# A two-layer streaming encoder: branch B's gate stays in PSUM, v's statistics go to GpSimd, and the first two tiles' blocks, x and stores come in another order

## The chip, the cores and the metric

The kernel runs on the 8 cores of one Trainium2 chip. Each core has two prompt sequences of 2,048 tokens and 64 sample tokens of its own; the weights are the same for all, and the cores exchange nothing. The metric is the device time of the slowest core in microseconds, median of several runs.

## The reference, cut to what matters

Two layers; each computes, with D = 1,024 (`reference.py`):

```
h = rmsnorm(x);  proj = h @ w_in                       # 13 column groups of 1024
A: y_a = a_b * dwconv3(a_c * a_x) * silu(a_z)
B: glu = b_in[:1024] * sigmoid(b_in[1024:])
   y_b = silu(layernorm(dwconv31(glu) + bias)) * silu(b_z)
C: y_c = gelu(c_u) * (W_s layernorm(gelu(c_v)) + b_s) * silu(c_z)
m = sum_k sigmoid(g_k + gate_b_k) * (y_k @ w_branch_k)
x = x + m @ w_out
```

After the second layer comes a last rmsnorm. The last rows of the conv inputs and the normalised v of the sample tokens are outputs too.

## The kernel before, in words

A core's tokens are cut into nine tiles of 384 to 512 columns (channels lie on the partitions), and the tiles go through both layers: 18 items, `n` = 0 to 17. Weights come in blocks of 128 x 4096 (four 128-column tiles; 34 blocks a layer) through a ring of four slots, `wring`. In DRAM they are float32 (`wblk`, 2.1 MB a block); a block's first loads are raw loads, issued on GpSimd's queue (POOL), which cast to bfloat16 on the way. After a chosen use (`store_no`) the bfloat16 block is stored from its slot to the internal tensor `wall`, and later loads read `wall` through SyncE's queue (SP). Blocks B1, V, A and UZ are stored at their first use, M, O and B2 at the first to third. 46 half blocks of layer 1 are converted DRAM to DRAM.

Nothing of the order is left to the hardware: a scheduler (`Sched`) writes one in-order stream per engine from estimated costs. `S.free[e]` is when engine `e` is free by the estimate, `S.est` when a resource is. PE's work is written out by the `ph_*` generators; after each group of 8 matmuls `tick` runs what was put off with `later(n, ...)`, tops up the ring (`ring_pump`) and advances the side chains (norm, v statistics, layernorm `lnb`, x loads), each step when its inputs are there by the estimate. Branch B's 31-tap convolution fills gaps: for half of the channels DVE accumulates in PSUM (`dve_chain`, started only when five of the eight PSUM banks are free), for the others ACT multiplies and POOL adds (`pacc`, `prod`).

`emit_load` (L427) issues a load. A raw load beyond the first four is written into POOL's stream as soon as the slot is free, by the estimate, at the time when POOL or PE is (L443). `wload` (L448) is called where PE takes up a block, and there queues the block's store on SP. A slot is free again when PE has read it and its store, if any, has landed.

The first two tiles go together through B1 (`ph_B1two`, L970): all four B1 blocks for tile 0, then the same four for tile 1, then V and A; their M and B2 come later. The first four loads wait for pieces of x: block 0 for the second piece of tile 0's x (`xn`), the others for the 6th and 8th piece of tile 1's (`xr`). `prep_ws` loads W_s and two bias tables for the spatial mix. Branch B's gate is made in `ph_B2` (L1299): ACT writes silu to an SBUF buffer (`tmp_t`), and DVE multiplies it a tick later with the convolution's result `co` (SBUF) into `yb`, of which `ph_Mb`'s products (PE) need all eight rows. In `ph_V` (L993) `stats` makes mean and variance of v per token: [128 x 4] operations on `st`, five on DVE and one (pow) on POOL; `apply` on ACT waits for them. At the end of a sequence `gfin` (the last 30 conv inputs) is halved on DVE and stored through SP.

Of the kernel before, what the change touches and what calls it, by code (L numbers as in the profile page):

```python
# [11 lines left out]
D = 1024  # L12
# [169 lines left out]
def build_program(n_seq, seq_len, samp_len=64):  # L182
# [32 lines left out]
    with es:  # L215
# [42 lines left out]
        def PB(b):  # L258
            return (("ps", b),)
# [145 lines left out]
        def tick():  # L405
            now[0] += 1
            run_due()
            ring_pump()
            advance()
            fillers()  # L410

# [16 lines left out]
        def emit_load(n):  # L428
            idx, l, key = plan[n]
            b = blk_id(key)  # L430
            s = n % NSLOT
            if ("wall", l, b) not in S.last_w:
                raw.add(n)
                gate = ((("xn", 1),), (("xr", 5),), (("xr", 7),), (("xr", 7),))[n] if n < NSLOT else ()
                DMA(wring[:, s, :], wblk[l, b], gate, (("w", s),), "w%d" % s, eng="pool", pipe=7.2)
            else:
                DMA(wring[:, s, :], wall[l, b], (("wall", l, b), ("wh", l, b)), (("w", s),), "w%d" % s, pipe=3.03)

        def ring_pump():
            while ring["next"] < len(plan) and ring["next"] < ring["use"] + NSLOT and ring["next"] - NSLOT not in live:  # L440
                n = ring["next"]
                if ("wall", plan[n][1], blk_id(plan[n][2])) not in S.last_w and n >= NSLOT:
                    if S.est((), (("w", n % NSLOT),)) > max(S.free["pool"], S.free["pe"]):  # L443
                        return
                emit_load(ring["next"])
                ring["next"] += 1

        def wload(idx, key):  # L448
            n = ring["use"]
            assert plan[n][0] == idx and plan[n][2] == key, (plan[n], idx, key)  # L450
            live.add(n)
            while ring["next"] <= n:
                assert ring["next"] - NSLOT not in live
                emit_load(ring["next"])
                ring["next"] += 1
            ring["use"] = n + 1
            l, b = plan[n][1], blk_id(key)
            if n in raw and ("wall", l, b) not in S.last_w and use_no[n] >= store_no[b]:
                DMA(wall[l, b], wring[:, n % NSLOT, :], (("w", n % NSLOT),), (("wall", l, b),), "ws%d" % (n % NSLOT),
                    pipe=3.03)  # L460
            slot_of[(idx, key)] = n
            return n % NSLOT

# [85 lines left out]
            ACT(B(b, NT), B(b, NT), AF.Ln, PB(b) + ("epsc",), PB(b), bias=epsc[:, 0:1])  # L549
            ACT(B(b, NT), B(b, NT), AF.Exp, PB(b), PB(b), scale=-0.5)  # L550

        def load_x(dst, dname, src, res, it, ok=None):
            v = xview(src, it)
            NT = it["NT"]
            for c in range(8):
                rd = () if res is None else ((res, it["t"], c),)
                if ok is not None:
                    yield lambda c=c: ok(c)
                yield ("sp", rd, ((dname, c),))
                DMA(dst[:, c, 0:NT], v[:, c, :], rd, ((dname, c),), "%sl%d" % (dname, c))  # L560

        def norm(it, eng, ok, okm, okl=None, src=None):
            l, NT, h = it["l"], it["NT"], H(it)
            xt, xname = src or (xn, "xn")
            for y in load_x(xt, xname, xin if l == 0 else x1, None if l == 0 else "x1", it, okl):
                yield y
            yield okm
            for y in rms_stats(it, xt, xname, eng):
                yield y
            b = it["rb"]  # L570
            yield ok
            for c in range(8):
                yield ("dve", ((xname, c),) + PB(b), (("hT", h, c),))
                STT(hT[:, h, c, 0:NT], xt[:, c, 0:NT], pcol(l, c, R_NG), B(b, NT), ALU.mult, ALU.mult,
                    ((xname, c), "par") + PB(b), (("hT", h, c),))
            banks.put(b)
# [374 lines left out]
        def ph_B1(it, prev):  # L951
            l, idx = it["l"], it["n"]
            halo_b(it, prev)
            b1_init(it, prev)
            for q in range(4):
                s = wload(idx, ("B1", q))
                for y in b1_block(it, q, s, (idx, ("B1", q))):
                    yield
            if it["end"]:
                def fin():  # L960
                    for gi, dst in ((0, nbp[l, it["q"]]), (1, nbs[l])):
                        if gi == 0 or len(it["segs"]) > 1:
                            g = gfin[:, gi].rearrange("p a b -> p (a b)")
                            TS(g, g, 0.5, ALU.mult, (("gfin", gi),), (("gfin", gi),))
                            DMA(dst, g, (("gfin", gi),), (("nb", l, it["q"], gi),), "ob%d" % gi)
                later(3, fin)

        def ph_B1two(it, it2, cn):
            halo_b(it, None)
            b1_init(it, None)  # L970
            b1_init(it2, it)
            idx = it["n"]
            sl = {}
            for who, q in tuple((w, q) for w in range(2) for q in range(4)):
                if who:
                    cn.finish()
                else:
                    sl[q] = wload(idx, ("B1", q))
                for y in b1_block((it, it2)[who], q, sl[q], (idx, ("B1", q)) if who else None, aside=bool(who)):
                    yield  # L980

        def ph_V(it):
# [27 lines left out]
            def c4(q):  # L1010
                return st[:, q:q + 4]
# [21 lines left out]
            def stats():  # L1033
                for s, (c0, rows, kind) in enumerate(chunks):
                    g = (("xr", 2 * s), ("xr", 2 * s + 1))
                    yield ("act", g, ())
                    ACT(v_t[0:rows, s, :], gv[0:rows, s, :], AF.Square, g, (("v", s), ("st", 2)),
                        scale=1.0 / 32.0, accum_out=st[0:rows, E2 + s:E2 + s + 1])
                yield ("dve", (SR[0], SR[1], SR[2]), ())
                TT(c4(S0), c4(S0), c4(S1), ALU.add, (SR[0], SR[1]), (SR[0],))  # L1040
                TT(c4(MM), c4(S0), c4(S0), ALU.mult, (SR[0],), (SR[3],))
                STT(c4(MM), c4(MM), -1.0 / (D * D), c4(E2), ALU.mult, ALU.add, (SR[3], SR[2]), (SR[3],))
                TS(c4(MM), c4(MM), 0.0, ALU.max, (SR[3],), (SR[3],), s2=EPS, op1=ALU.add)
                yield ("pool", (SR[3],), ())
                TT(c4(RR), c4(MM), mhalf[:, :], ALU.pow, (SR[3], "mhalf"), (SR[4],), eng="pool")
                yield ("dve", (SR[4],), ())
                STT(c4(NM), c4(S0), -1.0 / D, c4(RR), ALU.mult, ALU.mult, (SR[0], SR[4]), (SR[5],))
                for s, (c0, rows, kind) in enumerate(chunks):
                    yield ("act", (SR[5],), ())
                    for y in apply(s, c0, rows, kind):  # L1050
                        yield y
# [246 lines left out]
        def ph_B2(it, nxt):  # L1298
            idx, NT = it["n"], it["NT"]  # L1299
            s = None  # L1300
            offs = seg_offs(it, HB)
            for j in range(8):
                if j % 4 == 0:
                    s = wload(idx, ("B2", j // 4))
                bz = banks.get()
                hproj(it, s, j % 4, bz)
                if j % 4 == 3:
                    wdone(idx, ("B2", j // 4))
                t2 = tmps.get()
                ACT(tmp_t[:, t2, 0:NT], B(bz, NT), AF.Silu, PB(bz), TM(t2))  # L1310
                banks.put(bz)

                def e_y(j=j, t2=t2):
                    for (t0, n, kind, off) in offs:
                        TT(yb[:, j, t0:t0 + n], co[:, j, off:off + n], tmp_t[:, t2, t0:t0 + n], ALU.mult,
                           TM(t2) + (("co", j),), (("yb", j),))
                    tmps.put(t2)
                    if nxt is not None:
                        nxt["co_ok"].add(j)
                later(1, e_y)  # L1320
                yield
# [3 lines left out]
        def prep_ws(l):  # L1325
# [5 lines left out]
            rl = tuple((n1, j) for j in range(4, 8))  # L1331
            rb = tuple((n2, j) for j in range(4))
            yield ("sp", (), rw)
            DMA(wl, ws_in[l], (), rw, "pw", pipe=1.5)
            yield ("sp", (), rl)
            DMA(lb, lcb_in[l].partition_broadcast(128), (), rl, "pl", pipe=1.5)
            yield ("sp", (), rb)
# [82 lines left out]
        g0 = norm(items[0], "dve", lambda: True, lambda: True)  # L1420
        for _ in range(9):
            next(g0)
        emit_load(0)
        ring["next"] = 1
        cn1 = Chain(norm(items[1], "dve", lambda: True, lambda: True, None, (xb, "xr")), "norm1")
        for _ in range(8):
            cn1.step()
        ring_pump()
        hv = par[:, :, :, R_HALF:NROW].rearrange("p l c r -> p (l c) r")
        TS(hv, hv, 0.5, ALU.mult, ("par",), ("par",))  # L1430
        for _ in g0:
# [278 lines left out]
```

How the kernel before makes its waits and increments, by code:

```python
        def emit(eng_handle, name):  # L1582
            for waits, fn, inc in S.streams[name]:
                for key, val in waits:
                    eng_handle.wait_ge(sems[key], val)
                if fn is None:
                    continue
                ins = fn(eng_handle)
                ins.then_inc(sems[inc[0]], inc[1])
```

## Time and profile before

| | |
|---|---|
| median of 3 runs (all) | 4083.8 us (4083.1, 4083.8, 4228.31) |
| the profiled execution's own time | 4081.11 us |
| its span on the slowest core (core 7); others | 4079.5 us; 4059.4 to 4077.6 us |
| mean granted TensorE clock, core 7 | 0.988 of 2.4 GHz |
| busy: PE, DVE, POOL, ACT | 96%, 84%, 69%, 66% |
| chain that ended last, by engine | PE 82%, DMA 5%, issue 4%, DVE 3%, ACT 3%, POOL 2% |

The span runs from the first to the last instruction of a core. All rows are of core 7. PE is TensorE's matmuls, DVE VectorE, ACT ScalarE, POOL GpSimd, SPq the DMA issues of SyncE. The median stands 2.7 us above the profiled execution's time.

### The profile page before, as it was taken

What the parts mean: (1) busy time and instruction counts of PE and PEld (TensorE: products, weight loads), DVE (VectorE), ACT (ScalarE), POOL (GpSimd) and SP (SyncE); (2) the same over time, 40 slices, a digit from 0 to 9 for tenths busy, and PEclk for the clock granted to TensorE, in tenths of its full rate; (3) what the DMA queues carried; (4) which work ended last, traced back from release to release, by engine and by line L of the source; (5) the groups of instructions that cost most, each with busy time, mean ns of one, the idle gap of its engine ahead of it and who ended that gap; (6) DMA issues with size and microseconds to landing.
All of it is one profiled execution on the core that took longest, in us unless ns stands there. A gap on an engine that the chain in (4) does not pass through costs nothing.

```text
span 4079.5 us, 76821 instructions; the slowest of 8 cores (4059.4 to 4079.5 us)
## 1 busy us (share of the span) xinstructions
PE 3926.9 (96%) x20174; PEld 1957.6 (48%) x20174; DVE 3425.0 (84%) x5722; ACT 2707.0 (66%) x4521; POOL 2800.3 (69%) x2831
## 2 busy tenths in 40 slices
PE   5999989989999999999999999999999999999998
PEld 2444434434444555555454444444444455555554
DVE  6988679887879788889887997988799888888884
ACT  4765557656657476776765767667686757677763
POOL 3867668684857476768786794958668474858680
PEclk8999999999999999999999999999999999999999
DMA  7869786764888676777867888784545547666653
GB/s 161 191 149 196 171 199 209 189 186 160 216 214 227 217 239 232 243 222 233 216 194 232 178 201 206 186 229 173 184 173 169 202 171 250 206 232 208 214 199 122
DMA packets 167950, 815.90 MB, mean 200 GB/s; under 512 B 19552, under 2 KB 47072, under 8 KB 84960
## 3 DMA queue, kind: packets, MB, share of 16 engines
q1 hardware_dynamic: 146928, 687.67, 50.6%
q0 software_dynamic: 20160, 122.69, 18.8%
q8 instruction: 171, 2.80, 0.3%
q14 instruction: 259, 2.12, 0.2%
q10 hardware_dynamic: 432, 0.61, 0.0%
HBM read 848.91 MB, written 106.69 MB: 234 GB/s over the span
## 4 chain that ended last, share of the span: by engine, by line
PE 82%; DMA 5%; issue 4%; DVE 3%; ACT 3%; POOL 2%; SPq 0%; DVEq 0%; ACTq 0%; POOLq 0%
PE ps L475 76%; PE ps L999 5%; DMA wring<-wblk 3%; DVE ps L297 1%; POOL pacc L293 1%; DMA wall<-wring 1%; ACT tmp_t L285 1%; PE ps L1154 1%; ACT L285 1%; ACT prod L285 1%; DVE co L293 0%; DMA xr<-xin 0%; SPq L315 0%; ACT ps L285 0%; DMA gluT<-yb 0%
## 5 line engine op out<-in xcount | busy, mean ns | idle before, releaser
L475 PE MATMUL ps<-hT,wring 128*128 128x512 bf16 (+2 forms) x13808 | 2791.7, 360 | 71.8 <-DMA wring<-wblk 36.9
L293 POOL TENSOR_TENSOR pacc<-pacc,prod 128x512 f32<-128x512 f32 (+2 forms) x1563 | 1799.4, 1178 | 420.1 <-ACT prod L285 417.6
L475 PEld LDWEIGHTS ps<-hT,wring 128*128 128x128 bf16 x13808 | 1348.6, 98 | 1418.3 <-issue 114.0
L297 DVE SCALAR_TENSOR_TENSOR ps<-gluT,par_t,ps 128x512 f32<-128x512 bf16 (+2 forms) x2613 | 1669.6, 698 | 20.9 <-ACT ps L285 20.9
L285 ACT ACTIVATE prod<-gluT,par_t 128x512 f32<-128x512 bf16 (+2 forms) x1599 | 1045.5, 678 | 345.4 <-POOL pacc L293 341.5
L285 ACT ACTIVATE tmp_t<-ps 128x512 f32<-128x512 f32 (+2 forms) x882 | 476.6, 553 | 452.5 <-PE ps L475 426.5
L293 POOL TENSOR_TENSOR tmp_t<-tmp_t 128x512 f32<-128x512 f32 (+2 forms) x288 | 332.5, 1158 | 163.5 <-DVE tmp_t L297 62.5
L297 DVE SCALAR_TENSOR_TENSOR tmp_t<-tmp_t,ps 128x512 f32<-128x512 f32 (+2 forms) x432 | 271.7, 629 | 148.6 <-PE ps L475 98.3
L285 ACT ACTIVATE tmp_t<-ps,par_t 128x512 f32<-128x512 f32 (+2 forms) x432 | 272.4, 638 | 181.7 <-PE ps L475 165.2
L475 PE MATMUL ps<-yb,wring 128*128 128x512 bf16 (+2 forms) x1152 | 250.4, 361 | 12.9 <-DVE yb L293 12.3
L475 PE MATMUL ps<-ya,wring 128*128 128x512 bf16 (+2 forms) x1152 | 249.9, 360 | 6.7 <-DVE hT L297 6.5
L297 DVE SCALAR_TENSOR_TENSOR ps<-tT,par_t,ps 128x512 f32<-128x512 f32 (+2 forms) x288 | 201.0, 698 | 57.3 <-ACT ps L285 57.3
L475 PE MATMUL ps<-yc,wring 128*128 128x512 bf16 (+2 forms) x1152 | 248.3, 358 | 0.5 <-ACT tmp_t L285 0.5
L293 DVE TENSOR_TENSOR tmp_t<-ps,tmp_t 128x512 f32<-128x512 f32 (+2 forms) x288 | 182.2, 633 | 79.3 <-ACT tmp_t L285 76.7
L310 POOL COPY hal_a<-tT 128x2 f32<-128x2 f32 x144 | 29.2, 203 | 307.9 <-DVE tT L293 299.4
L475 PE MATMUL ps<-mT,wring 128*128 128x512 bf16 (+2 forms) x1152 | 230.6, 361 | 8.4 <-DMA wring<-wblk 6.4
L999 PE MATMUL ps<-wring,hT 128*128 128x512 bf16 (+1 forms) x1056 | 231.6, 379 | 0.9 <-ACT xr L285 0.9
L285 ACT ACT_TABLE_LOAD x156 | 200.1, 1283 | 41.2 <-PE ps L475 24.7
L285 ACT ACTIVATE ps<-tT,par_t 128x512 f32<-128x512 f32 (+2 forms) x144 | 93.6, 650 | 158.5 <-DVE tT L293 147.5
L297 DVE SCALAR_TENSOR_TENSOR gluT<-tmp_t,ps 128x512 bf16<-128x512 f32 (+2 forms) x152 | 88.3, 581 | 108.3 <-ACT tmp_t L285 101.8
L293 DVE TENSOR_TENSOR co<-co,ps 128x512 f32<-128x512 f32 (+2 forms) x288 | 172.6, 632 | 6.7 <-ACT ps L285 0.6
L475 PEld LDWEIGHTS ps<-yb,wring 128*128 128x128 bf16 x1152 | 113.0, 98 | 128.4 <-issue 18.9
(94 smaller groups left out, 3135.4 us busy)
## 6 DMA issues: line engine op xcount, KB each, us to landing
wring<-wall SPq DMA_DIRECT2D x506, 1024.0 KB, 6.1
wring<-wblk POOLq DMA_DIRECT2D x94, 1024.0 KB, 12.3
wall<-wring SPq DMA_DIRECT2D x45, 1024.0 KB, 11.2
wall<-wblk POOLq DMA_DIRECT2D x46, 512.0 KB, 7.9
xr<-xin SPq DMA_DIRECT2D x48, 256.0 KB, 11.6
x<-xr SPq DMA_DIRECT2D x40, 256.0 KB, 8.6
xn<-x SPq DMA_DIRECT2D x40, 256.0 KB, 9.8
xr<-x SPq DMA_DIRECT2D x40, 256.0 KB, 6.2
```

The source lines that it names most:

```text
L285: S.op("act", lambda e: e.activation(out=out, in_=in_, func=func, **kw), reads=reads, writes=writes, cost=c)
L293: S.op(eng, lambda e: e.tensor_tensor(out=out, in0=in0, in1=in1, op=op), reads=reads, writes=writes, cost=ecost(eng, out, False))
L297: S.op("dve", lambda e: e.scalar_tensor_tensor(out=out, in0=in0, scalar=scalar, in1=in1, op0=op0, op1=op1), reads=reads, writes=writes, co ...
L310: S.op(eng, lambda e: e.tensor_copy(out=out, in_=in_), reads=reads, writes=writes, cost=0.15)
L475: ins = e.matmul(B(b, NT), lhsT=wtile(s, t, kk), rhs=rhs(kk), start=(kk == 0), stop=(kk == 7))
L999: ins = e.matmul(B(b, 512, rows), lhsT=hT[:, h, kk, c0:c0 + rows], rhs=wring[:, sV[hf], kk * 512:(kk + 1) * 512], start=(kk == 0), stop=(k ...
L1154: ins = e.matmul(ps[:, bs * 512 + c0:bs * 512 + c0 + rows], lhsT=v_t[0:rows, s, j * 128:(j + 1) * 128], rhs=wsT[0:rows, l, j, 0:rows], sta ...
```

## The change

Eight edits. (1) The first four raw loads all wait for the second piece of tile 0's x. (2) Tile 1's x loads wait until block 1 has landed, W_s and the tables (layer 0) until block 3 has. (3) The stores of the four B1 blocks in `ph_B1two` move from tile 0's pass to tile 1's. (4) A store is queued as soon as its block has landed by the estimate. (5) A raw load is written only when PE's time is 2 us past the freeing of its slot. (6) `ph_B2`'s silu is written in place in PSUM, and the product reads it there, so the bank is kept one tick longer. (7) v's small statistics run on POOL, now seven operations. (8) `gfin` is halved on POOL.

```diff
 def tick():
             ring_pump()
+            store_pump()
 def emit_load(n):
-                gate = ((("xn", 1),), (("xr", 5),), (("xr", 7),), (("xr", 7),))[n] if n < NSLOT else ()
+                gate = (("xn", 1),) if n < NSLOT else ()
 def ring_pump():
-                    if S.est((), (("w", n % NSLOT),)) > max(S.free["pool"], S.free["pe"]):
+                    if S.est((), (("w", n % NSLOT),)) + 2.0 > S.free["pe"]:
                         return
-        def wload(idx, key):
+        def store(n):
+            l, b = plan[n][1], blk_id(plan[n][2])
+            if n in raw and ("wall", l, b) not in S.last_w and use_no[n] >= store_no[b]:
+                DMA(wall[l, b], wring[:, n % NSLOT, :], (("w", n % NSLOT),), (("wall", l, b),), "ws%d" % (n % NSLOT),
+                    pipe=3.03)
+        def store_pump():
+            for n in range(max(ring["use"], NSLOT), ring["next"]):
+                if S.est((("w", n % NSLOT),)) <= S.free["pe"]:
+                    store(n)
+        def wload(idx, key, hold=False):
-            if n in raw and ("wall", l, b) not in S.last_w and use_no[n] >= store_no[b]:
-                DMA(wall[l, b], ...)
+            if not hold:
+                store(n)
 def load_x(..., aft=None):
+                if aft is not None:
+                    rd += (aft,)
 def ph_B1():
-                            TS(g, g, 0.5, ALU.mult, (("gfin", gi),), (("gfin", gi),))
+                            TS(g, g, 0.5, ALU.mult, (("gfin", gi),), (("gfin", gi),), eng="pool")
 def ph_B1two():
                 if who:
                     cn.finish()
+                    store(q)
                 else:
-                    sl[q] = wload(idx, ("B1", q))
+                    sl[q] = wload(idx, ("B1", q), hold=True)
 def stats():
-                yield ("dve", (SR[0], SR[1], SR[2]), ())
-                TT(c4(S0), c4(S0), c4(S1), ALU.add, (SR[0], SR[1]), (SR[0],))
-                TT(c4(MM), c4(S0), c4(S0), ALU.mult, (SR[0],), (SR[3],))
-                STT(c4(MM), c4(MM), -1.0 / (D * D), c4(E2), ALU.mult, ALU.add, (SR[3], SR[2]), (SR[3],))
-                TS(c4(MM), c4(MM), 0.0, ALU.max, (SR[3],), (SR[3],), s2=EPS, op1=ALU.add)
-                yield ("pool", (SR[3],), ())
+                yield ("pool", (SR[0], SR[1], SR[2]), ())
+                TT(c4(S0), c4(S0), c4(S1), ALU.add, (SR[0], SR[1]), (SR[0],), eng="pool")
+                TS(c4(S0), c4(S0), -1.0 / D, ALU.mult, (SR[0],), (SR[0],), eng="pool")
+                TT(c4(MM), c4(S0), c4(S0), ALU.mult, (SR[0],), (SR[3],), eng="pool")
+                TT(c4(MM), c4(E2), c4(MM), ALU.subtract, (SR[3], SR[2]), (SR[3],), eng="pool")
+                TS(c4(MM), c4(MM), 0.0, ALU.max, (SR[3],), (SR[3],), s2=EPS, op1=ALU.add, eng="pool")
                 TT(c4(RR), c4(MM), mhalf[:, :], ALU.pow, (SR[3], "mhalf"), (SR[4],), eng="pool")
-                yield ("dve", (SR[4],), ())
-                STT(c4(NM), c4(S0), -1.0 / D, c4(RR), ALU.mult, ALU.mult, (SR[0], SR[4]), (SR[5],))
+                TT(c4(NM), c4(S0), c4(RR), ALU.mult, (SR[0], SR[4]), (SR[5],), eng="pool")
 def ph_B2():
-                t2 = tmps.get()
-                ACT(tmp_t[:, t2, 0:NT], B(bz, NT), AF.Silu, PB(bz), TM(t2))
-                banks.put(bz)
-                def e_y(j=j, t2=t2):
-                        TT(yb[:, j, t0:t0 + n], co[...], tmp_t[:, t2, t0:t0 + n], ALU.mult, ...)
-                    tmps.put(t2)
+                ACT(B(bz, NT), B(bz, NT), AF.Silu, PB(bz), PB(bz))
+                def e_y(j=j, bz=bz):
+                        TT(yb[:, j, t0:t0 + n], co[...], ps[:, bz * 512 + t0:bz * 512 + t0 + n], ALU.mult, ...)
+                    banks.put(bz)
 def prep_ws(l):
-            DMA(wl, ws_in[l], (), rw, "pw", pipe=1.5)
+            DMA(wl, ws_in[l], (("w", 3),) if l == 0 else (), rw, "pw", pipe=1.5)
 start of the program
-        emit_load(0)
-        ring["next"] = 1
-        cn1 = Chain(norm(items[1], "dve", lambda: True, lambda: True, None, (xb, "xr")), "norm1")
+        ring_pump()
+        cn1 = Chain(norm(items[1], "dve", lambda: True, lambda: True, None, (xb, "xr"), ("w", 1)), "norm1")
-        ring_pump()
```

## Rows read from the trace of the kernel before

**Rows 1.** The page, part 1: busy us (share of the span) xinstructions.
```profile
PE 3926.9 (96%) x20174; PEld 1957.6 (48%) x20174; DVE 3425.0 (84%) x5722; ACT 2707.0 (66%) x4521; POOL 2800.3 (69%) x2831
```

**Rows 2.** Windows: stretch, us, busy of each engine, granted clock, DMA share, GB/s.
```profile
30.00:66.00 36.00, 20.11 (x87) 8.52 (x85) 20.99 (x32) 16.23 (x27) 8.22 (x9) 0.81 0.97 185
66.00:110.00 44.00, 39.64 (x167) 16.52 (x166) 38.56 (x59) 28.62 (x43) 36.11 (x32) 0.92 0.45 104
...
300.00:400.00 100.00, 92.42 (x418) 40.87 (x417) 90.58 (x124) 56.31 (x88) 71.33 (x63) 0.98 1.00 188
...
780.00:900.00 120.00, 103.42 (x459) 45.22 (x457) 92.78 (x142) 61.75 (x95) 105.17 (x91) 0.96 0.76 190
900.00:2000.00 1100.00, 1090.13 (x5979) 577.96 (x5977) 938.78 (x1667) 735.39 (x1278) 750.42 (x817) 1.00 0.73 219
```

**Rows 3.** Waits of PE, whole span: us in total, times, longest us.
```profile
PE ps L475 <- DMA wring<-wblk: 43.3, 14, 12.8
...
PE ps L475 <- DVE yb L293: 12.3, 2, 11.9
```

**Rows 4.** Timeline of PE, first 110 us: start, us, what, [idle before <-releaser].
```profile
25.02 3.57 PE L491 MATMUL ps<-hT,wring 128*128 128x512 bf16 x8 [4.65 <-DMA wring<-wblk]
28.39 5.98 PE L475 MATMUL ps<-hT,wring 128*128 128x512 bf16 x24
...
47.12 15.45 PE L475 MATMUL ps<-hT,wring 128*128 128x512 bf16 x64 [12.75 <-DMA wring<-wblk]
65.70 1.89 PE L475 MATMUL ps<-hT,wring 128*128 128x512 bf16 x8 [3.13 <-DMA wring<-wblk]
...
76.84 0.38 PE L491 MATMUL ps<-hT,wring 128*128 128x512 bf16 x1 [3.64 <-DVE hT L297]
```

**Rows 5.** Timeline of POOL, SP, ACT and DVE, first 110 us.
```profile
27.98 0.55 POOL L315 DMA_DIRECT2D wring<-wblk  x1 [19.05 <-DMA xr<-xin]
29.94 1.06 POOL L315 DMA_DIRECT2D wring<-wblk  x2 [1.42 <-DMA xr<-xin]
...
47.05 60.80 SPq L315 DMA_DIRECT2D wall<-wring  x5
...
17.69 0.63 ACT L285 ACTIVATE hl<-tmp_t 128x512 bf16<-128x512 f32 x1 [2.96 <-DVE tmp_t L293]
...
21.97 5.36 DVE L297 SCALAR_TENSOR_TENSOR hT<-xn,par_t,ps 128x512 bf16<-128x512 f32 x8 [2.86 <-ACT ps L285]
```

**Rows 6.** Timeline of DVE, POOL and PE, 548 to 580 us (B2, item 2).
```profile
557.58 11.15 DVE L293 TENSOR_TENSOR yb<-co,tmp_t 128x512 bf16<-128x512 f32 x1
...
557.13 11.05 POOL L293 TENSOR_TENSOR pacc<-pacc,prod 128x512 f32<-128x512 f32 x9
...
576.54 3.19 PE L475 MATMUL ps<-yb,wring 128*128 128x512 bf16 x8 [11.92 <-DVE yb L293]
```

**Rows 7.** Lines by form, DVE and POOL: busy us, mean ns | idle before.
```profile
L293 DVE TENSOR_TENSOR co<-co,ps 128x512 f32<-128x512 f32 x160 | 103.7, 680 | 3.8 <-ACT ps L285 0.6
L293 DVE TENSOR_TENSOR yb<-co,tmp_t 128x512 bf16<-128x512 f32 x80 | 79.9, 1022 | 16.1 <-ACT tmp_t L285 15.9
...
L310 POOL COPY hal_a<-tT 128x2 f32<-128x2 f32 x144 | 29.2, 203 | 307.9 <-DVE tT L293 299.4 <-DVE st L293 6.9 <-issue 0.2
...
L293 POOL TENSOR_TENSOR st<-st,mhalf 128x4 f32<-128x4 f32 x18 | 18.6, 1035 | 55.1 <-DVE st L306 55.1
```

**Rows 8.** Waits of SP's queue, 700 to 900 us.
```profile
SPq L1585 <- DVE gfin L303: 16.1, 1, 16.1
```

**Rows 9.** Timeline of POOL, 760 to 800 us.
```profile
789.99 0.57 POOL L315 DMA_DIRECT2D wring<-wblk  x1 [6.99 <-DMA wall<-wring]
```

**Rows 10.** Waits of PE, 560 to 900 us.
```profile
PE ps L475 <- DMA wring<-wblk: 16.6, 6, 6.4
```

**Rows 11.** Waits of POOL, whole span.
```profile
POOL wring L315 <- PE ps L475: 36.9, 10, 8.0
```

**Rows 12.** The page, part 6: DMA issues, KB each, median us to landing.
```profile
wring<-wblk POOLq DMA_DIRECT2D x94, 1024.0 KB, 12.3
```

More of the change, by code:

```diff
@@ L457, in wload @@
             l, b = plan[n][1], blk_id(key)
-            if n in raw and ("wall", l, b) not in S.last_w and use_no[n] >= store_no[b]:
-                DMA(wall[l, b], wring[:, n % NSLOT, :], (("w", n % NSLOT),), (("wall", l, b),), "ws%d" % (n % NSLOT),
-                    pipe=3.03)
+            if not hold:
+                store(n)
             slot_of[(idx, key)] = n
@@ L550, in rms_stats, with load_x @@
             ACT(B(b, NT), B(b, NT), AF.Exp, PB(b), PB(b), scale=-0.5)
-        def load_x(dst, dname, src, res, it, ok=None):
+        def load_x(dst, dname, src, res, it, ok=None, aft=None):
             v = xview(src, it)
@@ L560, in load_x, with norm @@
                 DMA(dst[:, c, 0:NT], v[:, c, :], rd, ((dname, c),), "%sl%d" % (dname, c))
-        def norm(it, eng, ok, okm, okl=None, src=None):
+        def norm(it, eng, ok, okm, okl=None, src=None, aft=None):
             l, NT, h = it["l"], it["NT"], H(it)
             xt, xname = src or (xn, "xn")
-            for y in load_x(xt, xname, xin if l == 0 else x1, None if l == 0 else "x1", it, okl):
+            for y in load_x(xt, xname, xin if l == 0 else x1, None if l == 0 else "x1", it, okl, aft):
                 yield y
@@ L1308, in ph_B2 @@
                     wdone(idx, ("B2", j // 4))
-                t2 = tmps.get()
-                ACT(tmp_t[:, t2, 0:NT], B(bz, NT), AF.Silu, PB(bz), TM(t2))
-                banks.put(bz)
-                def e_y(j=j, t2=t2):
+                ACT(B(bz, NT), B(bz, NT), AF.Silu, PB(bz), PB(bz))
+                def e_y(j=j, bz=bz):
                     for (t0, n, kind, off) in offs:
-                        TT(yb[:, j, t0:t0 + n], co[:, j, off:off + n], tmp_t[:, t2, t0:t0 + n], ALU.mult,
-                           TM(t2) + (("co", j),), (("yb", j),))
-                    tmps.put(t2)
+                        TT(yb[:, j, t0:t0 + n], co[:, j, off:off + n], ps[:, bz * 512 + t0:bz * 512 + t0 + n], ALU.mult,
+                           PB(bz) + (("co", j),), (("yb", j),))
+                    banks.put(bz)
                     if nxt is not None:
```

## The prediction, made before the changed kernel ran

> **What bounds the kernel now.** I read the page's busy times first. PE works 3926.9 us of 4079.5 [rows 1], so idle time and slow clock are all that an edit off PE can win; PE's own work stays as it is. Next came the table by stage [rows 2]: from 900 to 2000 us PE idles 9.9 us in 1,100, while from 780 to 900 it idles 16.6 us in 120, and from 30 to 66 us 15.9 us in 36. So the loss sits in the first 900 us. The waits of PE name two causes that the change touches: raw weight loads, 43.3 us in 14 waits, and branch B's product `yb`, 12.3 us, of which one wait has 11.9 [rows 3]. The timeline of the start shows when blocks 1 and 3 come (47.12 and 65.70 us) and that the second tile's pass begins at 76.84 [rows 4]; the other queues show why: block 1 is asked for only at 27.98 us, when tile 1's x has landed [rows 5]. Last I looked at what DVE did during the 11.9 us [rows 6].
>
> **The sum** is made against the profiled execution, 4081.1 us (span 4079.5); the median is 2.7 us above it.
>
> *Order at the start (edits 1 to 3).* DMA is nearly full there (share 0.97 from 30 to 66 us [rows 2]), so bytes decide. Up to block 3's arrival at 65.7 us came four raw blocks (8.4 MB), x of two tiles (4.2), parameters (0.6), W_s and tables (1.6) and three stores (3.1), the second at 47.05 [rows 5]: by the sizes in the code 17.9 MB in about 65 us, 275 GB/s. The new order leaves stores and tables behind: 13.2 MB, so blocks and x are all there at about 49 us. PE can begin when `hT` is made: 21.97 us [rows 5] plus 0.7, say 23; block 0 has then landed too (4.8 MB, about 18 us). Block 0 took 9.4 us before (28.39 + 5.98 - 25.02 [rows 4]); then 7 us a block (418 matmuls in 92.42 us [rows 2], 32 in a block), the last not begun before 49: tile 0's pass ends at 53 to 56. Tile 1's x, last piece at about 49, needs square, add, the two-part sum, Ln, Exp and two table loads until its first `hT`; from the first of these on ACT to `hT` tile 0 took 4.3 us [rows 5], with what comes ahead and the tables I take 8. That gives 57 at best; as ACT and DVE also carry conv pieces, I take 59, against 76.84: **-18 us**. Ends: -23 if nothing waits (23 + 9.4 + 21), -10 if x comes last and its chain is slower. The four stores moved behind cost nothing: DMA is at 0.45 from 66 to 110 us [rows 2], and V's load needs its slot only when PE has left block 0 the second time (66 us); with 12.3 us to land [rows 12] it is there at 80, needed at 87. Without that cover each late block would cost its lateness, up to 7 us.
>
> *Gate in PSUM (edit 6).* DVE multiplies `co` by a PSUM operand elsewhere in 680 ns; with both operands in SBUF the product takes 1022 on the mean [rows 7], 27 us more over 80. One product took 11.15 us and ended with an uninterrupted run of nine POOL adds, 11.05 us [rows 6]: I read it as DVE, with both operands in SBUF, shut out for as long as POOL goes on adding. Most of these 27 us lie beside PE's work; the path has the one wait of 11.92 us, and the eight matmuls behind it took 3.19 us instead of 1.89 [rows 4, 6], since the clock had fallen to its lower level. **-13 us**. ACT's silu into PSUM instead of SBUF costs nothing: same width, same engine, and ACT is at 66% [rows 1]. Ends: 0, if what is next is as late (a raw merge block takes 12.3 us to land [rows 12], nearly two blocks of PE's work); -16 with small waits of the first such tile. The bank kept 1.7 us longer can hold back the start of a conv chain and shuffle the streams; I count this in the range.
>
> Here a rule of the Trainium skill can be set against the row. SBUF — State Buffer, section "Who interferes with whom", says that a DVE instruction with two SBUF inputs contends with a GpSimd instruction that reads SBUF, and that the one that comes second is blocked until the first has finished. By that rule the product would have waited for one add; the trace shows it waiting through nine [rows 6]. With the rule's size this part would be -1, with the row's -13; the measurement decides.
>
> *v's statistics (edit 7).* POOL gets six more operations a tile, each between 203 ns (its smallest copy) and 1035 (its pow) [rows 7]: 1.2 to 6.2 us a tile on an engine with 31% idle. Behind them in POOL's stream wait conv adds and ring loads, and all now wait for ACT's squares; but before, the pow made the same stream wait for DVE, 55.1 us in all [rows 7]. The chain's result is needed a B2 and an M phase later, except in the first tiles. **0**, ends -4 and +4.
>
> *`gfin` on POOL and stores at landing (edits 4, 8).* Between 700 and 900 us SP once stood still for 16.1 us because DVE had not come to halving `gfin` [rows 8]; behind it in SP's stream are loads, x pieces and a store, and a store kept POOL waiting 6.99 us for a slot at 789.99 [rows 9]. The raw loads that follow cost PE 16.6 us in six waits [rows 10]. POOL can halve earlier, and the store no longer stands behind the block's use. Part of the 16.6 is only that 2.1 MB take some 8 us to fetch and PE uses a block in 7, so I take half: **-8 us**, ends 0 and -17. Layer 1's stores: **-1**.
>
> *Later ring loads (edit 5).* POOL waited 36.9 us for PE ahead of such loads [rows 11]; this goes. In its place each of 90 raw loads stands one or two groups of PE later. Where the landing is hidden this is free; where DMA is full (1.00 from 300 to 400 us [rows 2]) it is not. **+4**, ends 0 and +84 (24 loads of the two merge stages, 3.5 us each: 2 us and a group of 1.7).
>
> Sum: -18 - 13 + 0 - 8 - 1 + 4 = -36: 4081.1 - 36 = **4045 us**.
>
> **The rivals.**
> - *The forecast*, 4025 to 4068: chance 0.44.
> - *Only the start pays*: in B2 and at 780 us another wait (weights, conv results) ends as late. 4081 - 18 = 4063. For it: from 300 to 400 us DMA is full already. Against it: DVE's 11 us are pure waiting [rows 6]. 0.22.
> - *The start is not helped*: the order of issue changes, but tile 1's normalisation stands behind tile 0's conv work in the in-order streams as before, so that the second pass still begins near 77. 4081 - 18 (the other terms) = 4063. For it: x of tile 1 had landed by 30 us [rows 5], and `hT` came at 76 [rows 4]. Against it: PE's own wait for the last block lay in between. 0.10.
> - *Late ring, slower than before*: edit 5's delay of 3.5 us falls on the 24 raw loads of the merge stages of items 1 to 3, where 2.1 MB a block already come no faster than PE uses them. 4081 - 40 + 84 = 4125. It decides where the landing is at or after the need; there were six such waits from 560 to 900 us [rows 10] and fourteen in all [rows 3]. Against it: with four slots a delay is shared by up to four blocks (then +21, and the sum is 4062). 0.12, a sixth of it above 4165.
> - *A stall of one add*: DVE waits behind POOL for a single add at most, and the 11.15 us have another cause that stays: only 1.2 us (11.05 / 9) of the 13 return, 4057. Against it: the product ends 0.5 us after the ninth add [rows 6]. 0.05. This is what the rule in the Trainium skill's SBUF — State Buffer, section named above, would give.
> - *All waits close*: start -23, gate -16, all 16.6 and a few us more: 4015 to 4020. 0.07.
>
> **How the numbers follow.** The likeliest case gives 4045. The range, **4015 to 4090**, takes in both 4063s, the shared form of the late ring and the best case, and leaves out most of the late ring (0.1) and of what lies beyond. About 2% is what a measurement of this kernel can tell from no change: below 4002 or above 4165. Below would need 82 us of the 152 that PE idles: 0.02. Above needs the late ring unshared: 0.02. Within: 0.96.
>
> **What would show it.** The second tile's pass begins at 57 to 62 us instead of 76.84, blocks 1 to 3 without a wait above 4 us. The product with `co` shows 680 ns in every row, and the wait for `yb` is gone. SP's wait for `gfin` falls below 8 us, and PE's waits for raw loads between 560 and 900 us to about 8. It is wrong if the second pass begins after 67, if PE's total wait for raw blocks behind the start exceeds the 27 us of before, or if the steady stage from 900 to 2000 us idles over 20 us, since all forecasts take that stage as unmoved.

## The result, and the profile after

| | before | after |
|---|---|---|
| undisturbed executions, us | 4083.1, 4083.8 | 4043.4, 4045.12, 4045.41 |
| ratio after to before, 95% interval | | 0.9906 [0.9882, 0.9930] |
| profiled execution: span, cores | 4059.4 to 4079.5 us | 4025.3 to 4043.5 us |
| mean granted clock, cores | 0.986 to 0.989 | 0.989 to 0.992 |

Ratios leave out executions in which one half of the chip ran at a visibly lower clock. The change gains 0.94%, 38.3 us between the two medians, and the interval is 0.24% to either side. Forecast were 4045 us, and 4045 came; but the terms of the sum were wrong in four places out of six, and their errors cancelled, so that the good total is luck. The step that failed outright is the one behind the chances: it said that a measurement can tell only about 2% from no change, and so forecast no gain that could be told; a gain of 0.94% was told clearly.

The page of the changed kernel, parts 1 and 6 (columns as in [rows 1, 12]). It is of core 0, the slowest, in whose trace 238 of PE's 20,174 matmul records are missing; everything below is therefore of core 7, as before the change.

```profile
PE 3906.7 (97%) x19936; PEld 1956.3 (48%) x20174; DVE 3377.1 (84%) x5639; ACT 2708.3 (67%) x4510; POOL 2809.1 (69%) x2925
...
wring<-wblk POOLq DMA_DIRECT2D x83, 1024.0 KB, 12.6
```

The raw loads fell from 94 [rows 12] to 83. With edit 4 alone they are 83 as well: a store that is queued earlier lets a later load of the same block read `wall`. The sum has no term for this.

Windows of core 7 (columns as in [rows 2]):

```profile
30.00:66.00 36.00, 25.95 (x116) 11.38 (x114) 26.45 (x34) 21.99 (x35) 17.62 (x13) 0.90 0.86 229
66.00:110.00 44.00, 38.85 (x166) 16.97 (x167) 39.29 (x60) 27.03 (x44) 32.20 (x28) 0.85 0.48 94
300.00:400.00 100.00, 94.26 (x430) 41.74 (x429) 87.22 (x134) 64.78 (x99) 86.20 (x82) 0.98 0.95 194
780.00:900.00 120.00, 119.64 (x579) 55.02 (x577) 107.29 (x164) 80.45 (x124) 111.62 (x101) 1.00 0.79 211
900.00:2000.00 1100.00, 1088.82 (x5950) 577.41 (x5949) 926.27 (x1645) 744.14 (x1292) 748.79 (x837) 1.00 0.76 222
```

Against [rows 2] PE does 5.8 us more work from 30 to 66 us, and from 780 to 900 it idles 0.4 us where it idled 16.6. From 900 to 2000 it idles 11.2 us (9.9 before): that stage was to stay as it is, and did.

Waits of PE, whole span of core 7 (us in total, times, longest):

```profile
PE ps L514 <- DVE hl L293: 37.6, 5, 19.6
PE ps L486 <- DVE co L293: 12.8, 2, 7.1
PE ps L486 <- DMA wring<-wblk: 10.7, 7, 4.4
...
PE ps L502 <- DVE hT L297: 6.3, 2, 3.7
...
PE ps L486 <- DVE yb L293: 0.7, 2, 0.3
```

The waits of [rows 3] are nearly gone: raw blocks 10.7 us instead of 43.3, `yb` 0.7 instead of 12.3. But the wait for `hl`, the last stage of a tile's normalisation before its sum over channels, has grown to 37.6 us. In the kernel before it was 23.1:

```profile
PE ps L503 <- DVE hl L293: 23.1, 2, 19.4
```

The longest of these waits, 19.4 and 19.6 us, stands ahead of the very first product in both kernels; the growth is behind it.

To see where the 38.3 us come from, I compared the time at which PE starts its n-th weight load from the ring, which means the same work in both kernels, as the mean over the eight cores of one profiled execution each. Stretches go by the time of before. As it rests on one execution of each, the total of this count can be off by 5 to 8 us (the control below, which changed nothing in the time, counts 4.5, and edit 6 alone counts 20.5 where its time gains 12).

| stretch of before, us | gain |
|---|---|
| 0 to 75 (second tile's pass begins) | 4.7 |
| 75 to 559 | 7.8 |
| 559 to 601 (B2 of item 2) | 13.8 |
| 601 to 823 | -0.9 |
| 823 to 938 (items 2 and 3) | 13.7 |
| 938 to the end | 2.0 |
| all | 41.1 |

### The profile page after: what moved, and what is told of

The parts are those of the page before. It is cut to its first block, busy times and chain, and to the rows that moved or that the text cites. A ratio compares the mean times of both kernels' runs of the same rounds, so it can differ in the third digit from the quotient of the medians.

```text
span 4043.5 us, 76617 instructions; the slowest of 8 cores (4025.3 to 4043.5 us)
## 1 busy us (share of the span) xinstructions
PE 3906.7 (97%) x19936; PEld 1956.3 (48%) x20174; DVE 3377.1 (84%) x5639; ACT 2708.3 (67%) x4510; POOL 2809.1 (69%) x2925
## 4 chain that ended last, share of the span: by engine, by line
PE 84%; DMA 5%; issue 4%; DVE 4%; ACT 3%; POOL 1%; SPq 0%; DVEq 0%; another core or an unknown queue 0%; ACTq 0%; POOLq 0%
PE ps L486 78%; PE ps L1013 4%; DMA wring<-wblk 2%; DVE ps L297 1%; DMA wring<-wall 1%; DVE co L293 1%; ACT tmp_t L285 1%; PE ps L1167 1%; ACT ps L285 1%; DMA wall<-wring 1%; POOL pacc L293 0%; ACT L285 0%; DVE tmp_t L293 0%; ACT co L285 0%; DMA ya<-mT 0%
## 5 line engine op out<-in xcount | busy, mean ns | idle before, releaser
L285 ACT ACTIVATE tmp_t<-ps 128x512 f32<-128x512 f32 (+2 forms) x738 | 403.4, 554 | 408.0 <-PE ps L486 379.0
L486 PEld LDWEIGHTS ps<-ya,wring 128*128 128x128 bf16 x1152 | 112.9, 98 | 117.5 <-issue 6.9
```

Source lines behind the costliest of these rows:

```text
L285: S.op("act", lambda e: e.activation(out=out, in_=in_, func=func, **kw), reads=reads, writes=writes, cost=c)
L486: ins = e.matmul(B(b, NT), lhsT=wtile(s, t, kk), rhs=rhs(kk), start=(kk == 0), stop=(kk == 7))
```

## The experiments

A kernel with "alone" is the kernel before with those edits and no others; the others are the changed kernel with one thing more or less. "Gain" in a stretch is counted as in the table above. Ratios are to the kernel before on the same chip.

**Edit 6 alone, the gate in PSUM.**

```diff
-ACT(tmp_t[:, t2, 0:NT], B(bz, NT), AF.Silu, ...); banks.put(bz)
+ACT(B(bz, NT), B(bz, NT), AF.Silu, ...)     # bank given back after the product
```

> The kernel before with edit 6 alone (branch B's gate kept in PSUM). Theory, DVE shut out by POOL's adds: PE's wait of 11.9 us for yb at 576 us goes, every product with co lasts 0.68 us, and the second item's B2 is the only place that gains: about 13 us, 4068 in all. Rival, the bank held a tick longer reorders the streams and the gain of the changed kernel at that place came from the order: the gain there is under 5 us, or products with co still last over 1.2 us.

Ratio 0.9971 [0.9959, 0.9982], 12 us. From 559 to 601 us the gain is 13.8 us, as in the full change. Timeline of DVE, POOL and PE (columns as in [rows 6]):

```profile
555.23 0.69 DVE L293 TENSOR_TENSOR yb<-co,ps 128x512 bf16<-128x512 f32 x1 [0.37 <-ACT ps L285]
...
548.68 11.07 POOL L293 TENSOR_TENSOR pacc<-pacc,prod 128x512 f32<-128x512 f32 x9
...
556.17 1.89 PE L475 MATMUL ps<-yb,wring 128*128 128x512 bf16 x8
```

POOL adds nine times without a pause here too, from 548.68 to 559.75 us, and in the midst of it the product takes 0.69 us instead of 11.15, and PE goes on without a wait at full pace.

**The control: the bank held, the gate in SBUF.** Edit 6 also keeps a PSUM bank one tick longer and so shuffles the written order; this run does that alone.

```diff
 ACT(tmp_t[:, t2, 0:NT], B(bz, NT), AF.Silu, ...)
-banks.put(bz)
 def e_y(j=j, t2=t2, bz=bz):
     TT(yb..., co..., tmp_t...); tmps.put(t2)
+    banks.put(bz)
```

> The kernel before with only the bank of branch B's gate kept one tick longer, as edit 6 keeps it, while silu still goes to SBUF and the product still reads two SBUF operands. Theory, DVE shut out by POOL's adds: nothing is gained in item 2's B2, products of several us remain, 4076 to 4084. Rival, the order that follows from the held bank gave edit 6 its 14 us: the same gain here, 4065 to 4070.

Ratio 1.0006 [0.9995, 1.0017]. Timeline of DVE, POOL and PE:

```profile
554.01 11.14 DVE L293 TENSOR_TENSOR yb<-co,tmp_t 128x512 bf16<-128x512 f32 x1
...
553.56 11.04 POOL L293 TENSOR_TENSOR pacc<-pacc,prod 128x512 f32<-128x512 f32 x9
...
572.96 3.57 PE L475 MATMUL ps<-yb,wring 128*128 128x512 bf16 x8 [11.90 <-DVE yb L293]
```

Not the order but the place of the operand makes the 11 us: for this row the stall of one add is out.

**Edits 1 to 3 alone, the start.**

```diff
-gate = ((("xn", 1),), (("xr", 5),), (("xr", 7),), (("xr", 7),))[n] if n < NSLOT else ()
+gate = (("xn", 1),) if n < NSLOT else ()
...  # x of tile 1 behind block 1, W_s behind block 3, B1's stores in tile 1's pass
```

> The kernel before with edits 1 to 3 alone (order of blocks, x, tables and B1's stores at the start). Theory, tile 1's normalisation stands behind conv work in the in-order streams: blocks 1 to 3 come without a wait, x of tile 1 has landed by 46 us, yet the second pass begins at about 71 us, 5 us earlier than before; 4072 to 4077 in all. Rival, the other edits hold the second pass back in the changed kernel: it begins before 62 us here, 4063 in all.

Ratio 0.9986 [0.9974, 0.9997], 6 us instead of 18; 4.6 us of gain at the start of the second pass. The reason stands in the timeline of the changed kernel, which starts alike. PE, then ACT, DVE and POOL:

```profile
23.19 5.09 PE L502 MATMUL ps<-hT,wring 128*128 128x512 bf16 x8 [2.59 <-DVE hT L297]
28.07 27.88 PE L486 MATMUL ps<-hT,wring 128*128 128x512 bf16 x120
66.93 0.59 PE L514 MATMUL ps<-hl,ones 128*128 128x512 bf16 x1 [10.98 <-DVE hl L293]
...
71.65 5.19 PE L502 MATMUL ps<-hT,wring 128*128 128x512 bf16 x8 [3.71 <-DVE hT L297]
...
49.63 1.14 ACT L285 ACTIVATE tmp_t<-xr 128x512 f32<-128x512 f32 x2
...
57.81 2.17 ACT L285 ACTIVATE tmp_t<-xr 128x512 f32<-128x512 f32 x4
65.35 0.63 ACT L285 ACTIVATE hl<-tmp_t 128x512 bf16<-128x512 f32 x1 [5.38 <-DVE tmp_t L293]
68.02 1.28 ACT L285 ACT_TABLE_LOAD   x1 [2.03 <-PE ps L515]
...
53.97 1.81 DVE L293 TENSOR_TENSOR tmp_t<-tmp_t 128x512 f32<-128x512 f32 x1
...
59.13 1.07 DVE L293 TENSOR_TENSOR tmp_t<-tmp_t 128x512 f32<-128x512 f32 x1
60.37 1.49 DVE L293 TENSOR_TENSOR tmp_t<-tmp_t 128x512 f32<-128x512 f32 x1 [0.17 <-DVE tmp_t L293]
...
45.37 9.87 POOL L293 TENSOR_TENSOR pacc<-pacc,prod 128x512 f32<-128x512 f32 x8 [33.33 <-ACT prod L285]
...
56.73 6.26 POOL L293 TENSOR_TENSOR pacc<-pacc,prod 128x512 f32<-128x512 f32 x4
```

The order of the transfers does what it should: tile 0's pass runs from 23.19 to 55.95 us without a wait for a block (three had held it up 20.5 us together, [rows 4]). But tile 1's squares start only at 49.63 and the last four only at 57.81, written into ACT's stream between tile 0's conv work; of the seven adds that sum them the five beside POOL's adds (until 62.99 us) take 1.07 to 1.81 us and the two after them 0.69; then come `hl`, the sum, a table load, Ln, Exp and `hT`. PE waits 14.69 us in all (10.98 and 3.71). Most of the wait only changed its name.

**Tile 1's chain written earlier; its sum in PSUM; both.** Changed kernel, with:

```diff
-DMA(wring..., wblk..., eng="pool", pipe=7.2)
+DMA(wring..., wblk..., eng="pool", pipe=5.0 if n < NSLOT else 7.2)   # first kernel
...
-acc = tmps.get()                # sum of squares in SBUF
+acc = banks.get() if inps else tmps.get()   # second: tile 1's sum in a PSUM bank
```

The first makes the scheduler believe that the first four blocks, and so tile 1's x behind them, land sooner. The third has both.

> The changed kernel with one number of the planner altered: the first four raw loads are estimated at 5.0 us each instead of 7.2, so that the plan expects tile 1's x earlier and writes its squares and adds further ahead in ACT's and DVE's streams. Theory, the second pass is held back by the place of tile 1's normalisation in the streams: it begins at about 65 us instead of 71, 4037 to 4041 in all. Rival, it is held back by data (x lands late): the streams then wait for x and it begins at 70 us or later.

> The changed kernel, where only tile 1's sum of squares is gathered in PSUM, so that its adds on DVE read one SBUF operand instead of two. Theory, DVE is shut out by POOL's adds here too: the adds last 0.7 us each instead of 1.1 to 1.8, and the second pass begins 3 to 4 us earlier, at about 67 us. Rival, the adds' length does not matter, as ACT's squares come last: under 1 us.

> The changed kernel with both: the estimate of 5.0 us and tile 1's sum in PSUM. If place and shut-out add up, the second pass begins at about 62 to 64 us, 4034 to 4039 in all; if one hides the other, at 65.

Timelines of ACT and PE, first kernel:

```profile
40.95 0.63 ACT L285 ACTIVATE tmp_t<-xr 128x512 f32<-128x512 f32 x1 [0.83 <-DMA xr<-xin]
...
67.82 5.19 PE L502 MATMUL ps<-hT,wring 128*128 128x512 bf16 x8 [3.71 <-DVE hT L297]
```

and of DVE and PE, second kernel:

```profile
56.09 0.70 DVE L293 TENSOR_TENSOR ps<-ps,tmp_t 128x512 f32<-128x512 f32 x1 [0.17 <-DVE ps L293]
...
65.76 5.19 PE L502 MATMUL ps<-hT,wring 128*128 128x512 bf16 x8 [3.71 <-DVE hT L297]
```

In the first, the squares begin at 40.95 us, after a short wait for x itself, 8.7 us before the changed kernel begins them. The second pass comes 3.8 us sooner. In the second kernel all seven adds take 0.70 us, and the pass comes 5.9 us sooner. Both together bring it to 64.94 us, 6.7 sooner. These times are of core 7 alone; on the mean of the eight cores the pass begins at 70.6 us in the changed kernel and at 67.8, 67.1 and 66.2 in these three, 2.8, 3.5 and 4.4 us sooner. So both reasons are real, and they overlap. Over the whole run: 0.9913 [0.9884, 0.9942] (4041.82 and 4044.58 us), 0.9895 [0.9866, 0.9923] (4035.59 and 4035.88) and 0.9914 [0.9886, 0.9943] (4040.45 and 4047.1). The second beats the kernel before clearly and has the lowest times of all; that it beats the changed kernel (0.9906 [0.9882, 0.9930]) is likely, not shown, since the intervals overlap. The first and the third give 6.7 us back between 220 and 304 us, where PE now waits once for ACT's `tmp_t`, 5.3 us in the third at 241.91 (at most 1.3 at a time in the changed kernel): the streams after the start are written in another order too.

**Edit 8 alone, `gfin` on POOL.**

```diff
-TS(g, g, 0.5, ALU.mult, (("gfin", gi),), (("gfin", gi),))
+TS(g, g, 0.5, ALU.mult, (("gfin", gi),), (("gfin", gi),), eng="pool")
```

> The kernel before with edit 8 alone (gfin halved on POOL). Theory A, SP standing behind the halving caused the late blocks from 780 to 900 us: PE's six waits there (16.6 us) shrink to under 6, 4062 to 4068 in all. Theory B, those late blocks come from when stores and ring loads are written: SP's wait goes, PE's waits stay within 4 us of 16.6, 4078 to 4083 in all.

Ratio 0.9993 [0.9980, 1.0006]. Waits of SP from 700 to 900 us, and of PE from 760 to 905:

```profile
SPq L1585 <- POOL gfin L303: 3.4, 1, 3.4
...
PE ps L475 <- DMA wring<-wblk: 11.9, 4, 9.0
```

SP's stall of 16.1 us [rows 8] is nearly gone, and PE's waits for raw blocks in this stage only fall from 16.6 us [rows 10] to 11.9. From 688 to 938 us the gain is 6.6 us: neither all of it, as theory A had it, nor none, as B had it.

**Edits 4 and 5: both, 5 alone, 4 alone.**

```diff
+def store_pump(): ...  # 4: queue the store when the block has landed, by the estimate
...
-if S.est((), (("w", n % NSLOT),)) > max(S.free["pool"], S.free["pe"]):
+if S.est((), (("w", n % NSLOT),)) + 2.0 > S.free["pe"]:   # 5
```

> The kernel before with edits 4 and 5 alone (stores queued at landing, ring loads written 2 us later). Theory A (gfin): PE's waits from 780 to 900 us stay within 4 us of 16.6, 4078 to 4084 in all. Theory B: they shrink to under 6, about 20 us gained there, 4060 to 4066 in all.

> The kernel before with edit 5 alone (ring loads written when PE is 2 us past the slot's freeing). Theory, the later place in POOL's stream costs at most what POOL's blocking cost: within 6 us of before, 4076 to 4086. Rival, edit 5 gave the 12 us of edits 4 and 5 together, because POOL no longer stands still for PE: 4066 to 4072.

> The kernel before with edit 4 alone (stores queued at landing). Theory, slots whose store stood behind the block's use come free earlier and the raw loads after them land in time: about 10 us from 600 to 950 us, 4068 to 4074. Rival, edit 5 gave it: within 4 us of before here.

Both 0.9965 [0.9938, 0.9993]; edit 5 alone 1.0022 [0.9975, 1.0068]; edit 4 alone 1.0001 [0.9990, 1.0013]. Each alone gains 12.8 and 13.7 us from 823 to 938 us, nearly as much as the full change there, and loses most of it elsewhere. Edit 5 loses 12.0 us between 2310 and 2722, where layer 1's raw loads now come late; its timeline of PE:

```profile
2553.81 2.69 PE L475 MATMUL ps<-hT,wring 128*128 128x512 bf16 x8 [3.42 <-DMA wring<-wblk]
2577.34 5.93 PE L475 MATMUL ps<-hT,wring 128*128 128x512 bf16 x16 [7.87 <-DMA wring<-wblk]
```

With the stores at landing that stretch gains 3.4 us instead. Edit 4 alone loses 6.7 us between 304 and 408, and more in other stretches (4.2 between 80 and 220). Its timeline of DVE, POOL and PE:

```profile
355.61 7.33 DVE L293 TENSOR_TENSOR yb<-co,tmp_t 128x512 bf16<-128x512 f32 x1
362.86 8.64 DVE L297 SCALAR_TENSOR_TENSOR ps<-gluT,par_t,ps 128x512 f32<-128x512 bf16 x13
...
355.01 6.15 POOL L293 TENSOR_TENSOR pacc<-pacc,prod 128x512 f32<-128x512 f32 x5
361.12 1.25 POOL L293 TENSOR_TENSOR co<-pacc,prod 128x512 f32<-128x512 f32 x1
...
372.34 3.57 PE L486 MATMUL ps<-hT,wring 128*128 128x512 bf16 x8 [9.83 <-DVE tmp_t L297]
```

No store stands in this chain: the streams are written in a slightly different order, and another product with both operands in SBUF fell into a run of POOL, which ends at 362.37 us. DVE stands still for 7.33 us; the conv pieces behind it run until 371.5, and what PE needs comes after them. Its raw waits fell from 43.3 us [rows 3] to 14.7, and the time stayed. With edit 6 no product with `co` took over 0.69 us. So there is good reason why the sizes of edits made alone, 12 + 6 + 3 + 14 + 9 = 44 us, need not add up, even if they come near the 38.3.

**Edit 7 alone, v's statistics on POOL, and the changed kernel without edit 7.**

```diff
-yield ("dve", (SR[0], SR[1], SR[2]), ())     # five operations on DVE, pow on POOL
+yield ("pool", (SR[0], SR[1], SR[2]), ())    # seven operations on POOL
```

> The kernel before with edit 7 alone (v's small statistics on POOL). Theory, the chain is hidden under B2 and M: within 5 us of before, 4076 to 4086. Rival, DVE's shut-outs of up to 4.8 us in these operations sat on the path in the first tiles: 5 to 10 us gained before 560 us.

> The changed kernel without edit 7 (v's small statistics back on DVE). Theory, the gain that edit 7 brings alone lies in waits that the other edits remove as well: within 4 us of the changed kernel, 4041 to 4049. Rival, it adds to the others: 4052 to 4056.

Alone 0.9978 [0.9967, 0.9990], 9 us; the changed kernel without it takes 4052.95 and 4057.27 us, 7.5 to 14 more than with it, beside 4078.1 to 4079.4 for the kernel before on the same chip (4083.1 and 4083.8 in the result), so that the difference is rather larger. In both runs the theory failed, and edit 7 counts on its own. Lines by form, kernel before, and the longest row with POOL beside it:

```profile
L297 DVE SCALAR_TENSOR_TENSOR st<-st 128x4 f32<-128x4 f32 x36 | 26.4, 733 | 18.6 <-POOL st L293 15.9 <-DVE st L293 1.8 <-ACT prod L285 0.2
...
317.48 4.81 DVE L297 SCALAR_TENSOR_TENSOR st<-st 128x4 f32<-128x4 f32 x1 [1.20 <-POOL st L293]
...
317.34 4.93 POOL L293 TENSOR_TENSOR pacc<-pacc,prod 128x512 f32<-128x512 f32 x4
```

and the changed kernel:

```profile
L293 DVE TENSOR_TENSOR yb<-co,ps 128x512 bf16<-128x512 f32 x80 | 52.8, 684 | 19.0 <-ACT ps L285 18.4
...
L293 POOL TENSOR_TENSOR st<-st,mhalf 128x4 f32<-128x4 f32 x18 | 18.8, 1044 | 2.7
L293 POOL TENSOR_TENSOR st<-st 128x4 f32<-128x4 f32 x72 | 14.7, 205 | 103.0 <-ACT v_t L285 66.6 <-ACT xr L285 29.3 <-POOL st L293 0.8
L306 POOL TENSOR_SCALAR st<-st 128x4 f32<-128x4 f32 x18 | 4.5, 251 | 3.5 <-POOL st L293 3.5
```

These 36 operations on four elements per partition took DVE 733 ns on the mean (the chain's other 54 took 502 and 262). The shortest took 161 ns and the longest 4,810: two operands in SBUF, as in the gate, and it ended with POOL's fourth add. POOL does the like in 205 ns on the mean (191 to 620), and its whole chain a tile costs about 2.3 us (42 us over 18 tiles, of which the pow, there before, has 19). Much of what I had counted as work that moves was waiting that goes. Where on PE's path it is won stays open. Alone, edit 7 first loses 6 us up to 601 (a product was shut out 7.33 us behind POOL in that stretch, as with edit 4 alone) and then gains 17; against the changed kernel without it, 6.5 of 8 us come after 2020. No single wait stands for it.

## Why the prediction was right in the total and wrong in its parts

- **The step that failed: "About 2% is what a measurement of this kernel can tell from no change"**, and with it the 0.96 for a result within 4002 to 4165. The two undisturbed times known of before lay 0.02% apart; the comparison resolves 0.24%, with more executions 0.12%. By my own sum, 36 of 4081 us, the kernel was to be 0.9% faster: the chance of a clear gain should have been nearly that of all cases below about 4070 us.
- **The sum**, -36 us, came to -38.3, and 4045 us lies in the range with the interval (4015 to 4090). The errors cancelled: the start gave 12 less than said, the statistics 9 more, and what is left over, about 6 more, falls to the edits of the late stage; this last figure is a remainder and was not measured by itself.
- **Order at the start, "with what comes ahead and the tables I take 8. ... I take 59"** failed: the second pass came at 71.65 us, beyond the 67 that I had named as the sign of error, and the term was 5 to 6 us instead of 18. The step on bytes was right: blocks and x came in time, tile 0's pass ended at 55.95 (53 to 56 said). From the last x I let the chain run as for tile 0, where nothing else is on ACT and DVE, and I misread that row: the 4.3 us run from `hl` (17.69 us), while the first square stands at 10.47, 11.5 us ahead of `hT`. From the end of the last square (14.74) it is 7.2 us, so that the 8 were fair for a chain left alone; the error is in taking it as left alone. ACT, kernel before:

```profile
10.47 4.27 ACT L285 ACTIVATE tmp_t<-xn 128x512 f32<-128x512 f32 x8
```

From tile 1's first square to its `hT` the changed kernel takes 21.1 us (49.63 to 70.76). The two kernels with tile 1's chain eased show what held it, on the mean of the cores: its squares stand too late in ACT's order (2.8 us), and its adds are held up beside POOL (3.5 us with the remedy of edit 6), 4.4 together. The other 7 us down to the 59 that I took no run took apart. The rival "start is not helped", 0.10, had this mechanism and was half right. It should have had the larger chance: its evidence was that x lay there from 30 us on and was used late.

- **Gate in PSUM, -13**, was right in size (13.8 us there, 12 over the whole run) and in cause. The granted clock from 576 to 580 us, behind the wait of 11.92 us, was 0.60, so mostly at 1.2 GHz, the lower of its two levels; with edit 6 alone, where PE had not idled, it was 1.00 from 556 to 564 us. The Trainium skill (SBUF — State Buffer, section "Who interferes with whom") says that a DVE instruction with at most one SBUF input, outside its 2-port modes, does not contend with GpSimd; the runs agree: 0.69 us in the midst of POOL's run. Its other rule, that whoever issues first holds the shared pair of ports for the whole instruction while the other blocks, fits the short delays (1.07 to 1.81 us at the start) and not the long ones: 11.14 us through nine adds, 7.33 us through a run of six. The rival "a stall of one add" thus describes most of the delayed products, but not the one that PE waited for.
- **v's statistics, 0**, ends -4 and +4, failed: -9. I priced what POOL gets and not what DVE is rid of. The mechanism that I used for the gate is there in these small operations too, at its clearest in the row of 4,810 ns, and the trace of the kernel before had it. How it reaches PE is not shown.
- **`gfin` and stores at landing, -8 and -1, and the later ring, +4**: together -5 was said; alone, edit 8 gave -3 and edits 4 and 5 gave -14. From 823 to 938 us 13.7 of the 16.6 us of idle time came back, not half. Edits 4 and 5 each do nearly all of this by themselves and edit 8 some of it, so no one of them has a term of its own. The loss by the late ring is seen, but in layer 1 (12 us in that stretch; over the whole run edit 5 alone is not told from no change), not in the 24 loads of the merge stages, and edit 4 takes it back. The rival "late ring" at 4125 did not come.
- **The signs named**: `yb` is no longer waited for, SP's wait for `gfin` is 0.8 us instead of 16.1, the raw waits from 560 to 900 us are 0.4 us (8 said), and the steady stage idles 11.2 us (limit 20).

## What to carry to other kernels

When a wait on a transfer is taken away, price what comes next as it stands in the in-order streams, with the work of the other tile that is written ahead of it, not as it runs alone. Look for DVE operations whose longest duration is many times their shortest: that is one row per form, and here it pointed at DVE standing behind POOL, at large tiles and at four elements alike. And where an edit's gain differs between "alone" and "with the rest", look for a stall that the shuffled order makes or hides, before it is put down to the edit.

## What the runs showed of the hardware

DVE with both operands in SBUF can be held through a whole run of POOL's back-to-back adds: nine hold it for 11.14 us, six for 7.33. It is not always so. Of the 80 products on 128x512 in the kernel before, three took over 5 us (11.15, 6.19 and 5.39) and ten 0.9 to 1.8 us, on every core; the rest were no longer than 0.8. Those of about one microsecond got in behind a single add, and then POOL's add took longer. DVE and POOL, kernel before:

```profile
352.45 1.09 DVE L293 TENSOR_TENSOR yb<-co,tmp_t 128x512 bf16<-128x512 f32 x1
...
352.96 3.39 POOL L293 TENSOR_TENSOR pacc<-pacc,prod 128x512 f32<-128x512 f32 x2
```

Two adds took 3.39 us here, where nine in a row take 11.05. At the start of the changed kernel it is the same: four adds take 6.26 us. Which of the two happens, and why, no run here settles.

One operand in PSUM ended both forms of the delay, with an operation no slower than the undisturbed one (0.69 against 0.68 us, all 80 products). For 128 x 4 elements POOL is nearly as quick as DVE at rest (205 against 161 ns, not the same operation) and far steadier (620 ns at most against 4,810).
